# Level exponents of both mixers on VectorE, three levels moved ahead of other work

## What was changed

GpSimd no longer makes exponents; its part of a head is the low parts of the weights alone. VectorE makes all seven levels, in both mixers in two calls: levels 0 to 2 first, then other work, then levels 3 to 6. In HGRN2 the work between is `chunk_factors`, which used to follow the exponents; in GLA it is the convolutions of v with `chunk_factors` inside them. The order in which HGRN2's levels are exponentiated and multiplied becomes 0 to 6 (before: 3, 4, 0, 1, 5, 6, 2).

```diff
-    POOL_LEVELS = 3
-    DVE_LEVELS = NL - POOL_LEVELS
...
-    ORDER = [0, 1, 2, 3, 4, 5, 6] if mx.gla else [3, 4, 0, 1, 5, 6, 2]
...
             def head(h, final):
-                pool.wait_ge(b_ready, h + 1)
-                for l in range(POOL_LEVELS):
-                    exponents(pool.tensor_tensor, l)
-                    pool.drain().then_inc(pool_diff, 1)
                 for j in range(2, NCH):
...
             def level_exps(h, n0, n1):
-                for l in ORDER[n0:n1]:
-                    if l < POOL_LEVELS:
-                        act.wait_ge(pool_diff, h * POOL_LEVELS + (l + 1))
-                    else:
-                        act.wait_ge(dve_diff, h * DVE_LEVELS + (l - POOL_LEVELS + 1))
+                for l in range(n0, n1):
+                    act.wait_ge(dve_diff, h * NL + (l + 1))
                     act.activation(ex[:, :, l, :], ex[:, :, l, :], ACT.Exp, scale=UNIT_G).then_inc(ex_ready, 1)
...
-                def level_exponents():
-                    for l in range(POOL_LEVELS, NL):
+                def level_exponents(l0, l1):
+                    for l in range(l0, l1):
                         exponents(nc.vector.tensor_tensor, l)
                         dve.drain().then_inc(dve_diff, 1)
...
-                        l, m = ORDER[n], LEVELS[ORDER[n]]
+                        l, m = n, LEVELS[n]
...
                     nc.vector.tensor_scalar(kd[:, :], k2[:, 0, :], 2.0, None, ALU.mult)
+                    level_exponents(0, 3)
                     for j in (2, 3):
...
                     dve.drain().then_inc(v_ready, 1)
-                    level_exponents()
+                    level_exponents(3, NL)
                 else:
...
                     nc.vector.tensor_mul(q[:, :], zc[:, 0, :], zc[:, 1, :])
-                    level_exponents()
+                    level_exponents(0, 3)
                     chunk_factors()
+                    level_exponents(3, NL)
```

More of the change, by code:

```diff
@@ L546, in mixer @@
         pO = ps("pO", [P, 4, P])
-        (w_hi_done, w_lo_done, proj, copied, f_ready, ln_done, b_ready, pool_diff, e_ready, exp_done, qk_ready,
+        (w_hi_done, w_lo_done, proj, copied, f_ready, ln_done, b_ready, e_ready, exp_done, qk_ready,
          ex_ready, turned, turned_out, kv, s_done, att, masked, o_done, o_out, s_in, s_out, og_done, og_out) = (
             sem(n) for n in ("w_hi_done", "w_lo_done", "proj", "copied", "f_ready", "ln_done", "b_ready",
-                             "pool_diff", "e_ready", "exp_done", "qk_ready", "ex_ready", "turned", "turned_out",
+                             "e_ready", "exp_done", "qk_ready", "ex_ready", "turned", "turned_out",
                              "kv", "s_done", "att", "masked", "o_done", "o_out", "s_in", "s_out", "og_done",
```

## The program it belongs to

```python
bcum = jnp.cumsum(gi, axis=2)
diff = bcum[:, :, :, None, :] - bcum[:, :, None, :, :]
decay = jnp.where(causal, jnp.exp(jnp.minimum(diff, 0.0)), 0.0)
att = jnp.einsum('bhtd,bhtsd,bhsd->bhts', qi, decay, ki)
```

## Baseline

| what | value |
|---|---|
| median of 3 runs | 4535.59 us (4531.42 to 4538.36) |
| profiled execution, own time | 4540.88 us |
| its span | 4539.1 us |
| busy share of the span PE / DVE / ACT / POOL | 91% / 83% / 36% / 44% |
| HGRN2 stretch, 216 to 736 us: busy PE / DVE / ACT / POOL | 455.88 / 419.22 / 244.03 / 188.74 us |
| GLA stretch, 2462 to 2850 us: busy PE / DVE / ACT / POOL | 317.90 / 300.24 / 161.01 / 106.48 us |

### Profiler output for the unedited kernel

One profiled execution on the slowest core, in us unless ns is written; L12 is line 12 of the kernel. 1 busy time (PEld: TensorE's weight loads), 2 busy tenths in 40 slices (PEclk: granted clock), 3 DMA queues, 4 the chain that ended last, 5 costly groups with the idle time before them and its releaser, 6 DMA issues. The chain is left out here.

```text
span 4539.1 us, 72999 instructions
## 1 busy us (share of the span) xinstructions
PE 4110.9 (91%) x24791; PEld 3707.8 (82%) x24791; DVE 3770.3 (83%) x6714; ACT 1645.4 (36%) x2312; POOL 1995.1 (44%) x1435
## 2 busy tenths in 40 slices
PE   7889987868899999999996878895999999999997
PEld 3588887866799999999985877884789999999996
DVE  7688885699788888999996786488978888999997
ACT  7544542213333333333334442321433333333333
POOL 3133432215544545566653221320745445565653
PEclk9999997988999999999997998797999999999998
DMA  9411112204999999999982110320899999999995
GB/s 366 160 47 57 47 42 81 62 27 111 310 361 362 363 360 359 365 363 359 363 317 68 54 41 20 99 62 6 202 356 361 363 361 362 359 362 362 360 363 205
DMA packets 616028, 1049.50 MB, mean 231 GB/s; under 512 B 229699, under 2 KB 388870, under 8 KB 615430
## 3 DMA queue, kind: packets, MB, share of 16 engines
q1 hardware_dynamic: 467814, 508.86, 33.1%
q0 software_dynamic: 147456, 536.94, 31.8%
q10 hardware_dynamic: 672, 2.62, 0.1%
HBM read 982.75 MB, written 65.54 MB: 231 GB/s over the span
## 5 line engine op out<-in xcount | busy, mean ns | idle before, releaser
L1922 POOL DMA_INDIRECT rows_ex<-in_peer_v,ctx_index x512 | 708.0, 1383 | 476.4 <-DVE row_acc_ex L1997 360.8
L1922 POOL DMA_INDIRECT rows_ex<-in_peer_u,ctx_index x512 | 586.6, 1146 | 628.9 <-DVE dots_ex L2000 501.8
L2083 PE MATMUL pu_ex<-h_hi,uT_hi_ex 128*128 128x384 f32 x2048 | 715.2, 349 | 1.9 <-ACT coef_ex L1947 1.0
L1997 DVE SCALAR_TENSOR_TENSOR row_acc_ex<-rows_ex,factor_ex,row_acc_ex 128x1024 f32<-128x1024 f32 x512 | 657.8, 1285 | 52.8 <-issue 11.2
L2083 PE MATMUL pu_ex<-h_lo,uT_hi_ex 128*128 128x384 f32 x2048 | 692.5, 338 | 0.0
L2083 PE MATMUL pu_ex<-h_hi,uT_lo_ex 128*128 128x384 f32 x2048 | 692.3, 338 | 0.0
L2091 PE MATMUL py_ex<-v_hi_ex,c_hi_ex 128*128 128x512 f32 x1536 | 622.6, 405 | 0.0
L2000 DVE CUSTOM_DVE_ANT_0 rows_ex<-rows_ex,h_row_ex 128x1024 f32<-128x1024 f32 x512 | 604.6, 1218 | 0.0
L2091 PE MATMUL py_ex<-v_lo_ex,c_hi_ex 128*128 128x512 f32 x1536 | 601.3, 391 | 0.0
L2091 PE MATMUL py_ex<-v_hi_ex,c_lo_ex 128*128 128x512 f32 x1536 | 601.0, 391 | 0.0
L1988 DVE TENSOR_TENSOR uT_lo_ex<-pT_ex,uT_hi_ex 128x512 fp32r<-128x512 f32 x512 | 352.0, 688 | 176.5 <-ACT uT_hi_ex L1936 168.0
(11 more groups left out here) (434 smaller groups left out, 8504.6 us busy)
## 6 DMA issues: line engine op xcount, KB each, us to landing
u_raw_ex<-in_peer_u SPq DMA_DIRECT2D x256, 512.0 KB, 6.8
v_raw_ex<-in_peer_v SPq DMA_DIRECT2D x256, 512.0 KB, 6.2
ada<-in_ada_w SPq DMA_DIRECT2D x24, 2048.0 KB, 9.1
gates<-stage_ro SPq DMA_DIRECT2D x12, 4096.0 KB, 16.0
g_raw_ex<-gates SPq DMA_DIRECT2D x256, 192.0 KB, 6.2
w_raw_hgrn<-in_hgrn_w_in SPq DMA_DIRECT2D x40, 512.0 KB, 4.1
w_raw_re<-in_peer_w_q SPq DMA_DIRECT2D x32, 512.0 KB, 3.7
w_raw_gla<-in_gla_w_in SPq DMA_DIRECT2D x25, 512.0 KB, 4.0
```

What stands on the lines that cost most here:

```text
L1922: pool.indirect_dma_start(out=rows[m % RING][:, :], out_offset=None, in_=a["peer_u" if m < TG * NC else "peer_v"].rearrange("l n d -> (l n ...
L1997: nc.vector.scalar_tensor_tensor(row_acc[g][:, :], rows[j][:, :], factor[:, j:j + 1], row_acc[g][:, :], ALU.mult, ALU.add).then_inc(row_fr ...
L2083: last_ = nc.tensor.matmul(pu[:, 0:TD], w[:, k, :], x[:, k, 0:TD], start=(k == 0 and w is uT_hi[b] and x is h_hi), stop=(k == DC - 1 and w ...
```

## Measured

Slower: a run takes 0.87% more time than it did.

The changed kernel is slower: 4577.10 us median of 4 runs (4571.88 to 4579.89) against 4535.85 us (median of 4 runs, 4531.42 to 4538.36) for the kernel before. That is 41 us; the ratio is 1.0087, 95% interval 1.0075 to 1.0099 (the two medians by themselves give 1.0091). The profiled execution took 4579.89 us, its span is 4578.1 us.

The account below looks back on a forecast made before the run. HGRN2 was taken as bound by TensorE, held up by GpSimd's low parts and `qk_ready`, GLA by VectorE; minus 25 and plus 7 us gave minus 18 from 4535.6: about 4518 us, 8 in 10 between 4502 and 4537.

Parts of the forecast that it names:

- minus 25 us in HGRN2: HGRN2 heads: 3.4 us gained in each of seven heads and 1 us in the last, minus 25 us.
- Both waits of TensorE in HGRN2 go: HGRN2, inside a head: TensorE's waits for low parts and `qk_ready`, 15.5 and 8.2 us, go; state products 4 us earlier.
- VectorE's added exponents pay for themselves: HGRN2, up to the state update: VectorE gains an estimated 6 us beside GpSimd's former exponents and pays 5.5 us.
- The gap of 3.23 us before the state update closes: HGRN2, VectorE's wait for TensorE at the state updates: it can close, taken as 3.4 us for each of seven heads.
- What follows the state update keeps its length: HGRN2, state update to last factor: the sum had no term for this stretch; assumed unchanged, no size stated.
- After the factors the head goes on at full speed: HGRN2, last factor to next scan: the sum had no term for this stretch or TensorE's clock; no size stated.
- The strongest way to the other side: Earlier low parts stall VectorE's exponents more, HGRN2's gap stays, GLA pays 5.5 us in four heads: 4558 us; slower 0.09.
- The last HGRN2 head, whose chain is VectorE's alone, gains 1 us: HGRN2's last head, with VectorE's chain alone: 1 us gained.
- GLA loses 7 us: GLA, VectorE's chain: pays 5.5 us, 1.6 us fall into a gap, about 2 us come back; plus 7 us.
- an even 1.8 us a head: GLA, each of four heads: about 1.8 us later.

## Review

### Why the prediction was wrong

The forecast was 4518 us, from minus 25 us in HGRN2 (the first mixer) and plus 7 us in GLA (the second); measured were 4577.1 us (4535.85 before), from plus 31 and plus 8. The main cause is in HGRN2: TensorE comes earlier, so GpSimd makes the low parts of the next head's weights earlier, and they fall into VectorE's level factors (the products of the exponentials with q and k), which lengthens these by 4.3 us a head; with the low parts held until the factors are done the kernel took 4546.6 us, 30.5 less. The second cause is that TensorE then idles 8.5 us before the scores and begins them at half clock, 2.3 us a head; with 60 matmuls whose product nobody reads in that idle time the kernel took 4563.0 us, 14.1 less. With the low parts held and 30 such matmuls it took 4530.9 us.

- *Both waits of TensorE in HGRN2 go, for the low parts and for the chunk factors (`qk_ready`), and TensorE comes 4 us earlier to the state products.* Right: the first vanished from its waits, the second fell from 16.2 to 1.9 us, and the state products began 5.2 us earlier after the scan (36.06 to 30.85 us).
- *VectorE's added exponents pay for themselves, because the others run undisturbed.* Right on balance: without its wait for TensorE, VectorE came to the state update 35.57 us after the scan before and 35.29 us after. They do not run undisturbed, though: most exponent operations took 0.48 us from the start, but in six of seven heads three of them met a low part and took 2.4 to 2.7 us.
- *The gap of 3.23 us before the state update closes and brings 3.4 us a head.* Mis-sized. The gap closed to nothing, but 3.23 us had been read from the one head of 65.1 us; the six others of 63.5 to 63.7 us showed 1.2 to 1.7 us. In the head that was compared, with a gap of 1.58 us, 1.86 us came back. With the low parts held and the unused matmuls a head was 2.0 us shorter than before the change, so this term was real.
- *What follows the state update keeps its length* (taken for granted in the sum). This is the step that failed. The stretch to the last factor grew from 8.48 to 12.78 us. Before, VectorE finished its factors at 516.9 us and GpSimd began the next head's low parts at 517.8 us: a margin of 0.9 us. Counted from the scan, the change brought the low parts forward by 5.2 us (46.5 to 41.3), with TensorE's projections, but VectorE's work only by the 1.86 us above, and two factor groups of 0.82 and 0.89 us then took 2.96 and 3.04 us. The Trainium skill (SBUF — State Buffer, Who interferes with whom) says that a VectorE instruction with two SBUF inputs contends with a GpSimd instruction that reads SBUF, that the port pair they share is an exclusive lock, and that the order of issue decides which of the two blocks. The trace agrees: each factor has two SBUF inputs, both groups started just after a low part, and one operation of each lost 2.1 us to a low part of 2.6 us; in the run with the low parts held, the masking, one input of which lies in PSUM, kept its 0.96 us beside them.
- *After the factors the head goes on at full speed* (also taken for granted). The stretch to the next scan grew by 2.33 us. TensorE had waited 0.9 us before its scores and ran them at a granted clock of 1.00, the 2.4 GHz level; after 8.5 us of waiting it ran the first of them at 0.50, the 1.2 GHz level. With unused matmuls in that wait they ran at 1.00 and the stretch was 17.86 us, as before the change (17.85).
- *The strongest way to the other side: low parts, now earlier, stall VectorE's exponents more, at 4558 us; any slower outcome had a chance of 9 in 100.* The right mechanism at the wrong place: at the exponents three operations a head were stalled where two had been, but a stalled factor ahead of the state update went in exchange. The loss lay at the factors behind the state update, 4.3 us a head, and it had been costed as no gain in HGRN2. The clock was not in it at all.
- *The last HGRN2 head, whose chain is VectorE's alone, gains 1 us.* Right: 0.9 us. No next head's low parts are made in it.
- *GLA loses 7 us, since its path is VectorE's and the added exponents fill a gap only in part.* Right in the total, in part by luck: the change in GLA alone cost 8.6 us, but the sum had an even 1.8 us a head, and the heads grew by 1.2, 2.1, 4.2 and 0.3 us. TensorE's wait for v, now behind three levels of exponents, rose from 6.8 to 18.8 us, and VectorE's wait for TensorE at the state update behind it from 0.6 to 2.9 us in the third head; the sum had no such wait. No run takes these apart.

### What to carry to other kernels

When work taken from one engine lets a second run ahead, follow what the second one releases: here the next weights' split moved with TensorE and met VectorE two stages later. A stage that clears its neighbour by 0.9 us in the timeline, with no wait between them, can lose that margin to any change; here a wait that fixes the order gave back 30.5 us. With the unused matmuls as well, the changed kernel came out 6.5 us below the kernel before (4530.9 against 4537.3). GLA's loss of 8.6 us is still in that; HGRN2 alone with both additions was not run, and would by these two figures come to an estimated 4522 us. And price a new wait of TensorE with the clock of what comes after it, on top of the wait; read the gap that a change is to close from several heads, as one head can be the odd one.

### What the runs showed of the hardware

- A GpSimd subtraction of 128x1024 (2.5 to 2.9 us) lengthened a VectorE operation on two SBUF tensors by 1.9 to 2.2 us, once for each GpSimd operation; shorter GpSimd operations of 128x320 in a row instead doubled VectorE's own (1.03 us for 0.48). The masking, with one input in PSUM, was not lengthened by the large one: in the run with the low parts held all its 40 operations took 0.96 us.
- The scores ran at a granted clock of 0.50 after a wait of 8.5 us, and also after one of 4.2 us; after waits of 0.9 us, and behind 60 matmuls whose product nobody reads, at 1.00. Those matmuls lay in time that was idle. The Trainium skill (TensorE: Matmul & The Clock Gate, Part 1) has the clock at one of two levels, the lower one after idling; the 0.50 and 1.00 of these stretches agree.
